# A fused decoder layer on eight cores: sample states moved head by head, their convolution in four parts, their first products in slot 0

## The chip, the cores and the metric

The kernel runs on all 8 cores of one Trainium2 chip. Each core takes one prompt of 2048 rows and 16 of the 128 decode samples; the cores do not exchange data. The time of a run is the device time of its slowest core, in microseconds. Each core has TensorE (PE: matrix products, with its weight loads shown as PEld), VectorE (DVE), ScalarE (ACT), GpSimd (POOL) and SyncE (SP, which here only issues DMAs). POOL issues DMAs too: those that convert f32 to bf16 and those that accumulate.

## The reference

One layer on prompts and on samples, then a last norm:

```python
h = rmsnorm(x, g_mix) * (1.0 + scale_m) + shift_m
q, k, v, g_ret, x_lru, g_lru = split(h @ w_in)            # 6 x 512 columns
o, s_ret = retention(rotary(q), rotary(k) * d**-0.5, v, s_ret)   # 4 heads, state 128 x 128 each
ret_out = silu(g_ret) * normalise(o)
xc, s_conv = causal_dwconv(x_lru, s_conv, w, b)           # width 4
hl, s_h = rg_lru(xc, s_h, ...)
x = x + gate_m * (concat(ret_out, hl * gelu(g_lru)) @ w_out)
h = rmsnorm(x, g_ffn) * (1.0 + scale_f) + shift_f
x = x + gate_f * ((gelu(causal_dwconv(h @ w_up_conv)) * (h @ w_up_gate)) @ w_down)
y = rmsnorm(x, g_final)                                   # modulation = silu(c) @ w_ada + b_ada
```

A sample is one row with its own states: 4 heads of 128 x 128 retention state (4 MB per core for 16 samples, read, scaled, added to and written back), three old rows of the width-4 convolution, and an LRU state.

## The kernel before

Each engine runs its own program; they are ordered by semaphores alone, so the order of the work is the order in which each engine's list was written out. A prologue loads modulation and input weights and prepares the first four row blocks. Then come 16 **slots**, `tau` = 0 to 15, one row block of 128 rows each (`pe_slot` L701, `act_slot` L1138, `dve_slot` L1487, `pool_slot` L1869, `sp_slot` L417), and then the FFN (`pe_ffn` and its counterparts) in four stages `s` = 0 to 3 of 512 rows, each with up products (22 blocks) and down products.

In a slot PE makes for its row block the products q and k (L655 with `win0`, `win1`), attention and state products (`pe_o_kv`), one column block of the LRU branch over 512 rows (`pe_L1`, L672), transposes of the normalised row block four ahead (`pe_x`, L647), of q and k (`pe_qkT`), v and the gate (L655 with `win2`, `win3`), the output projection of the block five before (`pe_O`, L801), the retention output's transposes of the block two before (`pe_retT`, into bank 6, copied out by `act_catr` L1128), background work (`pe_bg`) and the scores. `pe_fill` makes PE wait until a PSUM bank's last content is read.

The row block four or five ahead passes through one buffer `xt`: SP loads it (L410, once POOL has finished the block before), ACT squares it (`act_square`, L1074), POOL makes 1/rms (`pool_rr`), DVE scales it (`dve_scale`, L1353), POOL adds the shift (`pool_shift`, L1862), PE transposes it. Each engine has these steps in the midst of its slot's list.

**The samples' work** is spread over the slots. Their normalised row is ready before slot 0. `pe_bg` makes their products with `win0` to `win3` in slots 1 to 4 (L839, bank 3) and those of the LRU branch in slot 2 (L831, 64 small products, bank 5); ACT copies them out in `act_bg`. DVE rotates q in slot 2 and k in slot 5 (`dve_s_rope`, L1642). POOL makes the samples' convolution (`pool_s_conv`, L2000) in one piece of nine operations at the end of slot 4. In slots 10 to 13 the retention states go through one buffer `s_S` in four groups `g` of 4 samples, 1 MB each: PE reads the group against q (`pe_s_out`, L865, 32 f32 products), makes k times v per head (`pe_skv`, heads 0 and 1 in slot 10+g, 2 and 3 in slot 11+g), and DVE updates `s_S` head by head (`dve_s_state`, L1604). SP stores the whole group in slot 11+g once the fourth head is done (L490), waits for the store, loads the next group (L494), and only then loads the next row block (L410).

In slot 2 ACT's list ends: tanh of the gate, square of row block 7, the samples' copies, `act_catr` of block 0; PE's ends: `pe_bg`, `pe_retT`, scores.

The FFN's weights (bf16 from f32 in memory) use buffers that the slots free: POOL issues their loads from slot 14 on, `wdn_hi` last.

Of the kernel before, what the change touches and what calls it, by code (L numbers as in the profile page):

```python
# [820 lines left out]

def pe_bg(e, B, S, F, tau):
# [3 lines left out]
    if tau == 2:  # L826
        e.wait_ge(S["s_h"], 1)
        pe_fill(e, S, F, "5", "lg")
        for n in range(8):
            for kc in range(8):  # L830
                i = e.matmul(B["ps5"][:, n * NS:(n + 1) * NS], B["win%d" % (4 + n // 4)][:, kc, cols(n % 4)], B["s_hT"][:, kc, :],  # L831
                             start=kc == 0, stop=kc == 7)
        i.then_inc(S["full5"], 1)
    if 1 <= tau <= 4:
        j = tau - 1
        e.wait_ge(S["s_h"], 1)
        pe_fill(e, S, F, "3", "sp", j)
        for kc in range(8):
            i = e.matmul(B["ps3"][0:NS, :], B["s_hT"][:, kc, :], B["win%d" % j][:, kc, :], start=kc == 0, stop=kc == 7)  # L839
        i.then_inc(S["full3"], 1)  # L840
# [296 lines left out]
def act_slot(e, B, S, F, tau, c):  # L1137
# [23 lines left out]
    e.activation(B["sg%d" % (T % 2)][:], B["ps1"][:, :], AF.Tanh, scale=0.5).then_inc(S["tg"], 1)  # L1161
    if 1 <= tau < NT - 1:
        act_square(e, B, S, F, tau + 5, B["h"][:])
    if tau == 2:
# [2 lines left out]
    else:
        if tau >= 2:
            act_catr(e, B, S, F, tau - 2, ret_bank(tau - 2))
        act_bg(e, B, S, F, tau, c)  # L1170


def act_bg(e, B, S, F, tau, c):
    if tau == 2:
        e.wait_ge(S["full5"], F.up("5", "lg"))
        e.activation(B["s_xl"][:].rearrange("p a b -> p (a b)"), B["ps5"][:, 0:4 * NS], AF.Copy).then_inc(S["s_xl"], 1)
        e.activation(B["s_gl"][:].rearrange("p a b -> p (a b)"), B["ps5"][:, 4 * NS:8 * NS], AF.Gelu_apprx_tanh
                     ).then_inc(S["free5"], 1)
    if 1 <= tau <= 4:
        j = tau - 1  # L1180
        e.wait_ge(S["full3"], F.up("3", "sp", j))
# [1058 lines left out]
```

## Time and profile before

| | |
|---|---|
| median of 3 runs | 919.7 us (917.98 to 925.79) |
| the profiled execution, device time | 923.16 us |
| its span on the slowest core | 921.5 us (cores 915.1 to 921.5) |
| PE busy | 819.6 us, 89% of the span |
| DVE, ACT, POOL busy | 557.6, 420.8, 284.0 us |
| HBM read, written | 126.70 MB, 21.84 MB |

The profile is of one execution, on its slowest core, in microseconds from that core's first instruction. A busy PE is not PE at its peak: the durations of products overlap a little, and the same product takes longer at the lower of the two clocks. What a part is worth is read from the order of the work in its slot, and from the waits there.

### The profile page before, as it was taken

How to read it: one execution, taken by the hardware profiler on the slowest of the kernel's cores; microseconds unless marked ns; L12 is line 12 of the kernel's file. 1: busy time of each engine (PE TensorE's matmuls, PEld its weight loads, DVE VectorE, ACT ScalarE, POOL GpSimd, SP SyncE). 2: the span in 40 equal slices, each digit the busy share in tenths (PEclk: the TensorE clock that was granted, in tenths of full speed). 3: DMA queues.
4: the chain of work that ended last, by engine and by line, in shares of the span. 5: the costliest groups of instructions: out<-in, count | busy, mean ns of one | idle time of the engine just before them, and what ended most of it. 6: DMA issues, size and time to landing. Idle time of an engine off the chain costs nothing.

```text
span 921.5 us, 16131 instructions; the slowest of 8 cores (915.1 to 921.5 us)
## 1 busy us (share of the span) xinstructions
PE 819.6 (89%) x5188; PEld 410.7 (45%) x5188; DVE 557.6 (61%) x995; ACT 420.8 (46%) x711; POOL 284.0 (31%) x403
## 2 busy tenths in 40 slices
PE   0557899899989899889999599999999999999996
PEld 0533454455444444444555254444444444444442
DVE  0064788788988687884555224766337763366634
ACT  3023978687875566672233113443225433243410
POOL 4222446665575455641121141120410104200000
...
GB/s 214 171 165 174 184 177 116 92 111 164 190 138 131 174 185 177 185 177 162 204 241 192 143 72 136 23 23 2 80 142 33 24 1 73 127 99 1 1 39 77
DMA packets 52448, 111.03 MB, mean 120 GB/s; under 512 B 10336, under 2 KB 20240, under 8 KB 51088
## 3 DMA queue, kind: packets, MB, share of 16 engines
...
q8 instruction: 44, 0.72, 0.3%
...
HBM read 126.70 MB, written 21.84 MB: 161 GB/s over the span
## 4 chain that ended last, share of the span: by engine, by line
PE 61%; DMA 17%; DVE 9%; issue 5%; POOL 3%; ACT 2%; another core or an unknown queue 1%; DVEq 0%; SPq 0%; POOLq 0%; ACTq 0%
PE ps L956 17%; PE ps L930 13%; PE ps L926 13%; PE ps L655 6%; DMA sb_xr<-xp 4%; PE ps L801 4%; DMA sb_wada<-w_ada 4%; DMA sb_wdn_hi<-w_dn 4%; DMA sb_s_S<-st_ret 2%; PE ps L672 2%; PE ps L865 2%; DMA sb_xt<-x_scr 1%; DMA o_rets<-sb_s_S 1%; DMA x_scr<-sb_xr 1%; PE ps L647 1%
## 5 line engine op out<-in xcount | busy, mean ns | idle before, releaser
L930 PE MATMUL ps<-sb_hT,sb_wg 128*128 128x512 bf16 x704 | 166.3, 379 | 1.0 <-DVE sb_aT L1687 1.0
L926 PE MATMUL ps<-sb_hT,sb_wc 128*128 128x512 bf16 x704 | 166.3, 379 | 0.9 <-ACT sb_gn L1123 0.9
L1677 DVE SCALAR_TENSOR_TENSOR sb_ac<-ps,sb_vfm,sb_ac 128x511 f32<-128x511 f32 (+1 forms) x176 | 131.8, 749 | 54.0 <-ACT sb_ac L1222 37.5
L655 PE MATMUL ps<-sb_win,sb_hT 128*128 128x512 bf16 x512 | 122.5, 391 | 8.2 <-DMA sb_win<-w_in 5.9
L956 PE MATMUL ps<-sb_wdn_hi,sb_aT 128*128 128x512 bf16 x448 | 104.1, 384 | 7.6 <-DMA sb_wdn_hi<-w_dn 7.6
L930 PEld LDWEIGHTS ps<-sb_hT,sb_wg 128*128 128x128 bf16 x704 | 68.6, 98 | 84.8 <-issue 2.9
L926 PEld LDWEIGHTS ps<-sb_hT,sb_wc 128*128 128x128 bf16 x704 | 68.0, 98 | 81.0 <-issue 1.4
L1221 ACT ACTIVATE sb_ucar<-ps 128x2 f32<-128x2 f32 x88 | 15.2, 172 | 194.3 <-PE ps L926 194.1
L1862 POOL TENSOR_TENSOR sb_h<-sb_xt,sb_sh_row 128x1024 bf16<-128x1024 f32 x28 | 68.6, 2450 | 59.8 <-DVE sb_xt L1353 49.4
L1713 DVE TENSOR_TENSOR sb_yt<-ps,sb_gate_f 128x512 f32<-128x512 f32 x32 | 21.7, 690 | 105.6 <-PE ps L956 56.9
L655 PEld LDWEIGHTS ps<-sb_win,sb_hT 128*128 128x128 bf16 x512 | 49.2, 100 | 71.1 <-issue 22.7
L956 PEld LDWEIGHTS ps<-sb_wdn_hi,sb_aT 128*128 128x128 bf16 x448 | 44.2, 99 | 62.3 <-issue 10.8
L1222 ACT ACTIVATE sb_ac<-ps,sb_vfm 128x512 f32<-128x512 f32 x88 | 68.0, 773 | 0.1
L956 PE MATMUL ps<-sb_wdn_lo,sb_aT 128*128 128x512 bf16 x256 | 61.8, 385 | 3.0 <-ACT sb_f_us L1263 2.5
L672 PE MATMUL ps<-sb_hT,sb_win 128*128 128x512 bf16 x256 | 58.1, 379 | 3.3 <-DMA sb_win<-w_in 2.5
L1687 DVE TENSOR_TENSOR sb_aT<-sb_ac,ps 128x512 bf16<-128x512 f32 x88 | 59.6, 678 | 1.3 <-ACT sb_ac L1228 1.2
L1228 ACT ACTIVATE sb_ac<-sb_ac 128x512 f32<-128x512 f32 x88 | 55.3, 628 | 6.3 <-DVE sb_ac L1677 6.3
L2093 POOL TENSOR_SCALAR sb_ms<-sb_ss 128x1 f32<-128x1 f32 x16 | 3.0, 188 | 174.7 <-ACT sb_junk L1276 150.8
L1276 ACT ACTIVATE sb_junk<-sb_yt 128x1024 bf16<-128x1024 f32 x13 | 13.7, 1056 | 85.6 <-DMA sb_yt<-x_scr 51.1
L1079 ACT ACTIVATE sb_hT<-ps 128x1024 bf16<-128x1024 bf16 x32 | 33.0, 1030 | 42.8 <-PE ps L647 40.8
L1850 POOL TENSOR_SCALAR sb_ms<-sb_ss 128x1 f32<-128x1 f32 x32 | 7.8, 244 | 126.2 <-ACT sb_aT L1074 55.6
L1673 DVE TENSOR_TENSOR sb_ac<-sb_ac,sb_ubnd 128x2 f32<-128x2 f32 x66 | 10.5, 159 | 54.4 <-ACT sb_ac L1222 54.3
...
## 6 DMA issues: line engine op xcount, KB each, us to landing
...
```

Of the source, the lines that this page charges most:

```text
L655: i = e.matmul(ps, hT[:, kc, cols(T % 4)], B["win%d" % j][:, kc, :], start=kc == 0, stop=kc == 7)
L672: m = e.matmul(B["ps" + bank][:, :], B["win%d" % j][:, kc, cols(c)], hT[:, kc, :], start=kc == 0, stop=kc == 7)
L801: i = e.matmul(B["ps" + bank][:, :], lhsT, B["wout"][:, kc, cols(cb, 512)], start=kc == 0, stop=kc == 7)
L926: i = e.matmul(B["ps" + bu][:, :], wc[:, c, kc, :], B["hT0"][:, kc, :], start=kc == 0, stop=kc == 7)
L930: i = e.matmul(B["ps" + bg][:, :], wg[:, c, kc, :], B["hT0"][:, kc, :], start=kc == 0, stop=kc == 7)
L956: i = e.matmul(B["ps" + bank][:, :], B["aT"][:, m, cols(t)], wdn(B, m)[:, cols(cb, 512)], start=m == 0, stop=m == NFF - 1)
L1079: e.activation(norm_out(B, T)[:, :, cols(T % 4)], B["ps5"][:, :].bitcast(BF16).rearrange("p (k t) -> p k t", k=8), AF.Copy).then_inc(S["fr ...
L1222: e.activation(B["ac%d" % (m % 3)][:], B["ps" + bu][:, :], AF.Identity, bias=B["vfm"][:, cfb + m:cfb + m + 1], scale=B["vfm"][:, cfw + m * ...
L1228: e.activation(B["ac%d" % ((m - 1) % 3)][:], B["ac%d" % ((m - 1) % 3)][:], AF.Gelu_apprx_tanh).then_inc(S["u_gelu"], 1)
L1677: i = e.scalar_tensor_tensor(ac[:, sh:512], B["ps" + bu][:, 0:512 - sh], B["vfm"][:, o:o + 1], ac[:, sh:512], ALU.mult, ALU.add)
L1687: e.tensor_tensor(B["aT"][:, m - 1, :], B["ac%d" % ((m - 1) % 3)][:], B["ps" + bg][:, :], ALU.mult).then_inc(S["free" + bg], 1)
L1862: e.tensor_tensor(B["h"][:], B["xt"][:], B["sh_row"][:], ALU.add).then_inc(S["hh"], 1)
```

## The change

1. **States head by head.** SP stores each head of a group as soon as DVE is done with it (four stores of 256 KB, two semaphores, one for each pair of heads), and loads the next group in four loads, each pair once the pair's stores have landed. PE waits for the first pair of heads ahead of `pe_s_out`'s first product and for the second pair in its middle.
2. **Convolution in four parts.** `pool_s_conv` runs in slots 5 to 8, two or three operations each, between `pool_shift` and `pool_rs`, and no longer at the end of slot 4.
3. **First products in slot 0.** The samples' products with `win0`, `win1` and the LRU weights move from slots 1 and 2 to slot 0, ahead of the products with `win2` and `win3`, into banks 7, 4 and 5. ACT copies them there, ahead of the square of row block 5. DVE's two rotations move from slots 2 and 5 to slot 1.
4. **Slot 2's copy ahead of the square.** ACT's `act_catr` of block 0 stands ahead of the square of row block 7, and PE's `pe_retT` ahead of `pe_bg`.

```diff
 def sp_slot(e, G, B, S, F, tau):
     if tau == 10:
         e.wait_ge(S["s_prod"], 1)
-        sp_load_S(e, G, B, S, 0)
+        for half in range(2):
+            sp_load_S(e, G, B, S, 0, half)
     if 11 <= tau <= 13:
-        e.wait_ge(S["d_So"], 16 * (tau - 10))
-        sp_load_S(e, G, B, S, tau - 10)
+        for half in range(2):
+            e.wait_ge(S["d_So" + "ab"[half]], 32 * (tau - 10))
+            sp_load_S(e, G, B, S, tau - 10, half)
...
 def sp_store_S(e, G, B, S, F, g):
-    e.wait_ge(S["free4"], F.up("4", "skv", g, 3))
-    e.dma_start(out=G["o_rets"][4 * g:4 * g + 4].rearrange("b h k v -> k b h v"), in_=B["s_S"][:]).then_inc(S["d_So"], 16)
-def sp_load_S(e, G, B, S, g):
-    e.dma_start(out=B["s_S"][:], in_=G["st_ret"][4 * g:4 * g + 4].rearrange("b h k v -> k b h v")).then_inc(S["d_S"], 16)
+    for h in range(4):
+        bank = SKV_BANK[h]
+        e.wait_ge(S["free" + bank], F.up(bank, "skv", g, h))
+        e.dma_start(out=G["o_rets"][4 * g:4 * g + 4, h].rearrange("b k v -> k b v"), in_=B["s_S"][:, :, h, :]
+                    ).then_inc(S["d_So" + "ab"[h // 2]], 16)
+def sp_load_S(e, G, B, S, g, half):
+    for h in (2 * half, 2 * half + 1):
+        e.dma_start(out=B["s_S"][:, :, h, :], in_=G["st_ret"][4 * g:4 * g + 4, h].rearrange("b k v -> k b v")
+                    ).then_inc(S["d_S" + "ab"[half]], 16)
...
 def pe_slot(e, B, S, F, tau):       # slot 0
         pe_L1(e, B, S, F, 1)
+        pe_s_proj(e, B, S, F, 0)
+        pe_s_lru(e, B, S, F)
+        pe_s_proj(e, B, S, F, 1)
...
-    if tau == 2:
-        pe_bg(e, B, S, F, tau)
-        pe_retT(e, B, S, F, 0, ret_bank(0))
-    else:
-        if tau >= 2:
-            pe_retT(e, B, S, F, tau - 2, ret_bank(tau - 2))
-        pe_bg(e, B, S, F, tau)
+    if tau >= 2:
+        pe_retT(e, B, S, F, tau - 2, ret_bank(tau - 2))
+    pe_bg(e, B, S, F, tau)
...
+SP_BANK = ["7", "4", "3", "3"]
+def pe_s_proj(e, B, S, F, j):       # the products and copies themselves as before
+    bank = SP_BANK[j]
...
 def pe_s_out(e, B, S, F, g):
-    e.wait_ge(S["d_S"], 16 * (g + 1))
     for h in range(4):
+        if h % 2 == 0:
+            e.wait_ge(S["d_S" + "ab"[h // 2]], 32 * (g + 1))
...
 def act_slot(e, B, S, F, tau, c):   # slot 0
         act_L1(e, B, S, F, 1)
+        act_s_proj(e, B, S, F, 0)
+        act_s_lru(e, B, S, F)
+        act_s_proj(e, B, S, F, 1)
         act_square(e, B, S, F, 5, B["h"][:])
...
+    if tau == 2:
+        act_catr(e, B, S, F, 0, ret_bank(0))
     if 1 <= tau < NT - 1:
         act_square(e, B, S, F, tau + 5, B["h"][:])
-    if tau == 2:
-        act_bg(e, B, S, F, tau, c)
-        act_catr(e, B, S, F, 0, ret_bank(0))
...
 def dve_slot(e, B, S, F, tau, c):
         dve_kv(e, B, S, F, tau - 1, c)
+    if tau == 1:
+        for j in range(2):
+            dve_s_rope(e, B, S, F, j, c)
...
-    if tau == 2:
-        dve_s_rope(e, B, S, F, 0, c)
-    if tau == 5:
-        dve_s_rope(e, B, S, F, 1, c)
...
 def pool_slot(e, G, B, S, F, tau, c):
+    if 5 <= tau <= 8:
+        pool_s_conv(e, B, S, tau - 5, c)
     if tau >= 1:
         pool_rs(e, B, S, F, tau - 1, c)
...
 def pool_bg(e, G, B, S, F, tau, c):
-    if tau == 4:
-        pool_s_conv(e, B, S, c)
     if tau == 14:
-        e.wait_ge(S["d_So"], 64)
+        e.wait_ge(S["d_Soa"], 128)
+        e.wait_ge(S["d_Sob"], 128)
```

## Rows read from the trace of the kernel before

**Rows 1.** Windows: us, PE, PEld, DVE, ACT, POOL busy, clock, DMA share, GB/s

```profile
160.00:183.70 23.70, 19.66 (x137) 9.88 (x138) 18.62 (x37) 14.80 (x22) 16.04 (x27) 0.93 0.50 96
183.70:201.40 17.70, 17.42 (x134) 9.23 (x134) 15.34 (x32) 14.76 (x22) 9.74 (x15) 1.00 0.47 120
...
400.40:520.00 119.60, 107.53 (x883) 54.93 (x881) 62.08 (x102) 39.42 (x83) 23.06 (x27) 0.99 1.07 190
...
565.00:643.00 78.00, 78.00 (x375) 36.46 (x373) 53.67 (x94) 33.94 (x74) 9.07 (x11) 1.00 0.10 28
```

**Rows 2.** Waits of PE: total us, times, longest us

```profile
PE ps L956 <- DMA sb_wdn_hi<-w_dn: 7.6, 1, 7.6
...
PE ps L865 <- DMA sb_s_S<-st_ret: 4.8, 2, 3.7
```

**Rows 3.** Timeline of PE, slots 0 to 3: start, us, operation [idle before, releaser]

```profile
81.27 1.89 PE L655 MATMUL ps<-sb_win,sb_hT 128*128 128x512 bf16 x8 [1.10 <-DMA sb_win<-w_in]
87.93 3.21 PE L655 MATMUL ps<-sb_win,sb_hT 128*128 128x512 bf16 x8 [4.77 <-DMA sb_win<-w_in]
...
119.09 1.79 PE L831 MATMUL ps<-sb_s_hT,sb_win 128*128 128x16 bf16 x64 [0.50 <-ACT sb_hT L1079]
120.81 3.08 PE L839 MATMUL ps<-sb_win,sb_s_hT 128*16 128x512 bf16 x8
...
125.72 3.61 PE L655 MATMUL ps<-sb_win,sb_hT 128*128 128x512 bf16 x16
```

**Rows 4.** Timeline of ACT, slots 0 and 2: the squares of blocks 5 and 7

```profile
80.99 1.08 ACT L1074 ACTIVATE sb_h<-sb_xt 128x1024 bf16<-128x1024 f32 x1
...
121.10 1.06 ACT L1074 ACTIVATE sb_h<-sb_xt 128x1024 bf16<-128x1024 f32 x1 [1.18 <-DMA sb_xt<-xp]
```

**Rows 5.** Timeline of DVE, slots 1 to 3: gap, q rotation, next block's scaling

```profile
98.33 0.06 DVE L1362 MEMSET sb_u<- 128x1 f32 x1 [3.18 <-ACT sb_u L1102]
...
120.72 0.41 DVE L1648 TENSOR_TENSOR sb_s_m<-sb_s_proj,sb_s_rot 16x256 f32<-16x256 f32 x1
...
122.59 0.41 DVE L1654 TENSOR_TENSOR sb_s_proj<-sb_s_m,sb_s_m 16x256 f32<-16x256 f32 x1
...
126.91 1.28 DVE L1353 SCALAR_TENSOR_TENSOR sb_xt<-sb_xt,sb_rstd,sb_gs_row 128x1024 f32<-128x1024 f32 x1
```

**Rows 6.** Timeline of POOL, slots 4 to 6: convolution's first and last operation, what follows

```profile
161.57 0.30 POOL L2004 TENSOR_TENSOR sb_s_xc<-sb_s_xl,sb_vfm 128x64 f32<-128x64 f32 x1
...
165.82 0.24 POOL L2012 CAST sb_s_xcb<-sb_s_xc 128x64 bf16<-128x64 f32 x1
...
168.79 2.33 POOL L1862 TENSOR_TENSOR sb_h<-sb_xt,sb_sh_row 128x1024 bf16<-128x1024 f32 x1
...
193.04 1.03 POOL L1940 TENSOR_TENSOR sb_rs<-sb_vpe,sb_nhalf 128x4 f32<-128x4 f32 x1 [3.33 <-DVE sb_vpe L1430]
```

**Rows 7.** Timeline of PE, slot 5: row block 9's transposes and the products after them

```profile
171.37 0.61 PE L647 MATMUL ps<-sb_identb,sb_h 128*128 128x128 bf16 x8 [3.54 <-POOL sb_h L1862]
...
172.26 5.30 PE L655 MATMUL ps<-sb_win,sb_hT 128*128 128x512 bf16 x16
```

**Rows 8.** Timeline of DVE, slots 10 and 11: updates of heads 0 and 1

```profile
281.14 1.29 DVE L1604 SCALAR_TENSOR_TENSOR sb_s_S<-sb_s_S,ps 128x512 f32<-128x512 f32 x2 [0.62 <-DVE sb_s_proj L1594]
```

**Rows 9.** Timeline of SP, slot 11: start and duration of each issue

```profile
284.89 0.40 SPq L490 DMA_DIRECT2D o_rets<-sb_s_S  x1
291.47 0.72 SPq L494 DMA_DIRECT2D sb_s_S<-st_ret  x1
292.35 2.63 SPq L410 DMA_DIRECT2D sb_xt<-x_scr  x1
```

**Rows 10.** Timeline of PE: states' products of slots 11 and 12, slot 14's stall

```profile
302.11 5.32 PE L865 MATMUL ps<-sb_s_S,sb_s_QM 128*16 128x128 f32 x32 [3.68 <-DMA sb_s_S<-st_ret]
...
326.98 3.65 PE L865 MATMUL ps<-sb_s_S,sb_s_QM 128*16 128x128 f32 x32 [0.20 <-issue]
...
377.54 0.59 PE L683 MATMUL ps<-sb_xcb,sb_wi 128*128 128x512 bf16 x1 [2.93 <-ACT sb_catr L1133]
```

**Rows 11.** Timeline of ACT, slot 11: square of block 16 and the copy behind it

```profile
303.69 1.06 ACT L1074 ACTIVATE sb_h<-sb_xt 128x1024 bf16<-128x1024 f32 x1 [2.47 <-DMA sb_xt<-x_scr]
...
304.74 0.58 ACT L1133 ACTIVATE sb_catr<-ps 128x512 bf16<-128x512 bf16 x1
```

More of the change, by code:

```diff
@@ L100 @@
        "d_w0", "d_w1", "d_w2", "d_w3", "d_wri", "d_wout"] + ["d_win%d" % j for j in range(6)]
-    + ["d_acc0", "d_acc1", "d_x1st0", "d_x1st1", "d_xr0", "d_xr1", "d_xr2", "d_xr3", "d_x1r", "d_out", "d_outT", "d_S", "d_So"]
+    + ["d_acc0", "d_acc1", "d_x1st0", "d_x1st1", "d_xr0", "d_xr1", "d_xr2", "d_xr3", "d_x1r", "d_out", "d_outT", "d_Sa", "d_Sb", "d_Soa", "d_Sob"]
     + ["identb", "sp", "cst", "scT", "mods", "gsmh", "row", "sq", "rr", "hs", "h0", "hh", "rs_in", "rs", "ret", "rot", "tg", "sqr",
@@ L819, in pe_sum, with pe_s_lru @@
     i.then_inc(S["full" + bank], 1)
+SP_BANK = ["7", "4", "3", "3"]
+def pe_s_proj(e, B, S, F, j):
+    bank = SP_BANK[j]
+    e.wait_ge(S["s_h"], 1)
+    e.wait_ge(S["d_win%d" % j], 16)
+    pe_fill(e, S, F, bank, "sp", j)
+    for kc in range(8):
+        i = e.matmul(B["ps" + bank][0:NS, :], B["s_hT"][:, kc, :], B["win%d" % j][:, kc, :], start=kc == 0, stop=kc == 7)
+    i.then_inc(S["full" + bank], 1)
+def pe_s_lru(e, B, S, F):
+    e.wait_ge(S["s_h"], 1)
+    pe_fill(e, S, F, "5", "lg")
+    for n in range(8):
+        for kc in range(8):
+            i = e.matmul(B["ps5"][:, n * NS:(n + 1) * NS], B["win%d" % (4 + n // 4)][:, kc, cols(n % 4)], B["s_hT"][:, kc, :],
+                         start=kc == 0, stop=kc == 7)
+    i.then_inc(S["full5"], 1)
 def pe_bg(e, B, S, F, tau):
@@ L825, in pe_bg @@
         pe_ada(e, B, S, F, ADA_SLOT[tau])
-    if tau == 2:
[L827 to L840, printed above, removed]
+    if tau in (3, 4):
+        pe_s_proj(e, B, S, F, tau - 1)
     if tau == 9:
@@ L1161, in act_slot, with act_s_proj, act_s_lru @@
     e.activation(B["sg%d" % (T % 2)][:], B["ps1"][:, :], AF.Tanh, scale=0.5).then_inc(S["tg"], 1)
+    if tau == 2:
+        act_catr(e, B, S, F, 0, ret_bank(0))
     if 1 <= tau < NT - 1:
         act_square(e, B, S, F, tau + 5, B["h"][:])
-    if tau == 2:
-        act_bg(e, B, S, F, tau, c)
-        act_catr(e, B, S, F, 0, ret_bank(0))
[L1167 to L1170, printed above, removed]
-def act_bg(e, B, S, F, tau, c):
[L1174 to L1181, printed above, removed]
-        e.activation(B["s_proj"][:, cols(j, 512)], B["ps3"][0:NS, :], AF.Copy).then_inc(S["free3"], 1)
+    if tau >= 3:
+        act_catr(e, B, S, F, tau - 2, ret_bank(tau - 2))
+    act_bg(e, B, S, F, tau, c)
+def act_s_proj(e, B, S, F, j):
+    bank = SP_BANK[j]
+    e.wait_ge(S["full" + bank], F.up(bank, "sp", j))
+    e.activation(B["s_proj"][:, cols(j, 512)], B["ps" + bank][0:NS, :], AF.Copy).then_inc(S["free" + bank], 1)
+def act_s_lru(e, B, S, F):
+    e.wait_ge(S["full5"], F.up("5", "lg"))
+    e.activation(B["s_xl"][:].rearrange("p a b -> p (a b)"), B["ps5"][:, 0:4 * NS], AF.Copy).then_inc(S["s_xl"], 1)
+    e.activation(B["s_gl"][:].rearrange("p a b -> p (a b)"), B["ps5"][:, 4 * NS:8 * NS], AF.Gelu_apprx_tanh
+                 ).then_inc(S["free5"], 1)
+def act_bg(e, B, S, F, tau, c):
+    if tau in (3, 4):
+        act_s_proj(e, B, S, F, tau - 1)
     if tau == 8:
@@ L1517, in dve_slot @@
         dve_fin(e, B, S, F, tau - 1, c)
-    if tau == 2:
-        dve_s_rope(e, B, S, F, 0, c)
-    if tau == 5:
-        dve_s_rope(e, B, S, F, 1, c)
     if tau in BG_EARLY:
@@ L1643, in dve_s_rope @@
     e.wait_ge(S["d_rot"], 16)
-    e.wait_ge(S["free3"], F.up("3", "sp", j))
+    e.wait_ge(S["free" + SP_BANK[j]], F.up(SP_BANK[j], "sp", j))
     x = h4(B["s_proj"][:, cols(j, 512)])
@@ L1976, in pool_bg @@
         e.tensor_tensor(B["s_rs4"][:], B["s_vpe"][:], B["nhalf"][0:NS, 0:4], ALU.pow).then_inc(S["s_pow"], 1)
-        e.wait_ge(S["d_So"], 64)
+        e.wait_ge(S["d_Soa"], 128)
+        e.wait_ge(S["d_Sob"], 128)
         pool_load_up_kind(e, G, B, S, 4, "c", "w_upc")
@@ L1997, in pool_s_masks, with pool_s_conv @@
     i.then_inc(S["s_vg"], 1)
-def pool_s_conv(e, B, S, c):
+def pool_s_conv(e, B, S, part, c):
     w = V(B, "clw").rearrange("p (c k) -> p c k", k=4)
-    e.wait_ge(S["d_sst"], 32)
-    e.wait_ge(S["s_xl"], 1)
-    n = c(e.tensor_tensor(B["s_xc"][:], B["s_xl"][:], over(w[:, :, 3], NS), ALU.mult))
-    e.wait_ge(S["pool"], n)
-    n = c(e.tensor_tensor(B["s_xc"][:], B["s_xc"][:], over(V(B, "clb"), NS), ALU.add))
-    for k in range(3):
-        c(e.tensor_tensor(B["s_a"][:], B["s_cl"][:, :, k, :], over(w[:, :, k], NS), ALU.mult))
-        e.wait_ge(S["pool"], c.n)
-        n = c(e.tensor_tensor(B["s_xc"][:], B["s_xc"][:], B["s_a"][:], ALU.add))
+    if part == 0:
+        e.wait_ge(S["d_sst"], 32)
+        e.wait_ge(S["s_xl"], 1)
+        n = c(e.tensor_tensor(B["s_xc"][:], B["s_xl"][:], over(w[:, :, 3], NS), ALU.mult))
+        e.wait_ge(S["pool"], n)
+        c(e.tensor_tensor(B["s_xc"][:], B["s_xc"][:], over(V(B, "clb"), NS), ALU.add))
+        return
+    k = part - 1
+    e.wait_ge(S["pool"], c.n)
+    n = c(e.tensor_tensor(B["s_a"][:], B["s_cl"][:, :, k, :], over(w[:, :, k], NS), ALU.mult))
+    e.wait_ge(S["pool"], n)
+    n = c(e.tensor_tensor(B["s_xc"][:], B["s_xc"][:], B["s_a"][:], ALU.add))
+    if k == 2:
         e.wait_ge(S["pool"], n)
-    e.tensor_copy(B["s_xcb"][:], B["s_xc"][:]).then_inc(S["s_xc"], 1)
+        e.tensor_copy(B["s_xcb"][:], B["s_xc"][:]).then_inc(S["s_xc"], 1)
 def pool_load_up(e, G, B, S, k):
```

## The prediction

> **What bounds the kernel now.** I read the mean shares first, then the waits of PE, then each engine's timeline slot by slot, because a share over the whole span mixes stages with different limits. In an FFN stage PE is simply full: 78.00 us of work in a window of 78.00 us, at the full clock (2.4 GHz) [rows 1]. Nothing of the change lies there, so what the change can win must come from the slots and be carried through the FFN as an earlier start. The first FFN stage is the doubtful link: its DMA share is 1.07 (all engines taken), PE works 107.53 of 119.60 us [rows 1], and once waits 7.6 us for the last weights [rows 2].
>
> In the slots PE has work most of the time, but its list is in order, so one late input holds everything behind it. Four such places touch the change. In slot 0 PE waits 4.77 us for `win3`, and the eight products after that pause take 3.21 us where the same eight took 1.89 us at 81.27: the lower clock [rows 3]. In slot 2 the samples' products sit between PE and the next row block [rows 3]. In slot 5 PE waits 3.54 us for POOL's `h`, which is late, and the sixteen products behind take 5.30 us where 3.61 is usual [rows 3, 7]; slot 5 lasts 23.70 us, slot 6, with the same main work, 17.70 [rows 1]. In slot 11 PE waits 3.68 us for the retention states and their products then take 5.32 us instead of 3.65 [rows 10].
>
> **Part 3, slot 0 and slot 1.** The moved products are 64 small ones (1.79 us) and two sets of eight (1.89 us each at the full clock): 5.6 us of PE work [rows 3]. They stand between the LRU products and the products with `win2`, that is in a stretch where PE waits 1.10 us, works 1.89 and waits 4.77 us: 7.8 us until `win3` is there at 87.93 [rows 3]. 5.6 + 1.89 = 7.5 us fit in. So the work itself costs nothing, as long as `win3` is the cover; if the products ran at the lower clock, as the one in slot 2 did (3.08 us), they would overrun by about 2 us. In return PE has no pause of 4.77 us any more and the last eight products should take 1.89 instead of 3.21 us: **1.3 us gained** at slot 0's end.
>
> ACT's square of block 5 now waits behind the three copies: from 80.99 [rows 4] to about 86. Behind it hang POOL's 1/rms, DVE's scaling (1.28 us) [rows 5], POOL's shift (2.33 us) [rows 6], the transposes of block 5 in slot 1, and SP's load of block 6. 86 + 1.1 + about 1 + 1.3 + 2.3 = 91.7, while slot 0's products ended at 87.93 + 3.21 = 91.14 and other work of slot 1 comes first: just in time. DVE gets two rotations in slot 1; one runs from 120.72 to 123.00, 2.3 us in six operations, so 4.6 us for both, into a gap of 3.18 us [rows 5]. They overhang by 1.4 us. Behind them are the LRU scan and the mask of slot 1's scores, and those wait for ACT's end of the slot anyway, I think. Bounds for slots 0 and 1: a loss of 1.4 us to a gain of 1.3.
>
> **Parts 3 and 4, slot 2.** What leaves PE's list ahead of row block 3 is 0.50 us of waiting, 1.79 and 3.08 us of products, so PE could start the q and k of block 3 4.9 us before 125.72 [rows 3]. DVE loses one rotation, 2.3 us [rows 5]. ACT's copy moves ahead of the square and out of the way of PE's second LRU product; but the square itself still waits for a row block that came 1.18 us late [rows 4], and DVE's scaling at 126.91 [rows 5] hangs on that square. So the gain lies between 2.3 us (DVE's alone) and 4.9 us (PE's); nearer the second, with the late load off: 4.9 - 1.2 = **3.7 us**.
>
> **Part 2, slot 5.** The nine operations run from 161.57 to 166.06, 4.5 us [rows 6]. Right behind them on POOL are the load of modulation weights, `catl` and the shift that makes `h` at 168.79 [rows 6], for which PE waits [rows 7]. Without them `h` comes 4.5 us earlier, the 3.54 us go, and the products behind run at 3.61: 3.54 + 5.30 - 3.61 = **5.2 us**, within the 6.0 us that slots 5 and 6 differ by [rows 1]. DVE's second rotation also leaves slot 5, not needed for this. The four parts cost about 4.5/4 = 1.1 us each in slots 5 to 8, ahead of `pool_rs`. They are hidden by POOL's idle time there, 3.33 us in slot 6 waiting for DVE [rows 6]. Without that cover all 4.5 us would be late for `pool_rs`, then ACT's normalisation, then the bank that PE's scores need: the lower bound is 5.2 - 4.5 = 0.7 us. I take 5.2.
>
> **Part 1, slots 11 to 14.** Before, the store is issued at 284.89, when the fourth head is done; it takes 6.6 us until the load at 291.47, and the load 10.6 us until 302.11 [rows 9, 10]. Now heads 0 and 1, done at 282.4 [rows 8], are stored 2.5 us earlier, and their load can run while heads 2 and 3 are stored. PE wants the first pair at 302.11 - 3.68 = 298.4, the second 1.8 us later. With halves of the old durations the second pair is there at 284.89 + 3.3 + 5.3 = 293.5, at the worst at 302.1. So the wait goes and the products take 3.65 us: they end at 302.1, not at 307.4, 5.3 us earlier.
>
> What is late next: the second k-times-v product needs bank 6, which ACT's copy frees at 305.32, behind a square that waited 2.47 us for row block 16 [rows 11]. That load is issued right behind the states' load, at 292.35 [rows 9], and landed at 303.69, after 11.3 us. SP's waits for the two pairs now stand before it; the row block's table, x1's store and the modulation rows stand behind it on SP. It moves up with the second pair's load, by 0 to 3.3 us (half the store), and ACT can take it from 303.69 - 2.47 = 301.2 on. If it is there by then, the copy ends 2.47 us earlier, at 302.9: the gain is 307.4 - 302.9 = **4.6 us** (rounded up). If it isn't, 307.4 - 305.3 = 2.1 us. I take 4.6, since 11.3 us of transfer are ready to start up to 3.3 us earlier and 2.5 are wanted.
>
> Slot 10's load and slot 12's products had no wait of note (0.20 us) [rows 10]. The other wait for states is 4.8 - 3.7 = 1.1 us [rows 2]; the same copy holds part of it: **0.6 us** (0 to 1.1). In slot 14 PE waits 2.93 us for that copy [rows 10]; the last group's store is half gone by then, so the row load behind it may come earlier: **1.0 us** (0 to 2.9). POOL's wait for the stores at slot 14's end holds a weight load; the stores don't end later, so I count nothing.
>
> A rule that speaks against part 1: in the Trainium skill, page "DMA: Bandwidth & Descriptors", section "Anatomy of one DMA — SWDGE (gpsimd) path", a DMA costs about 2.0 us fixed plus its bytes at 436 GB/s. By it (an estimate) eight transfers of 256 KB take 8 x 2.6 = 20.8 us one after the other, two of 1 MB 8.8 us: 12 us lost per group instead of a gain, if they did not overlap. This case's own store of 1 MB took 6.6 us, more than the rule's 4.4, and rows 9 to 11 show two loads of one queue in flight together, so I count on overlap.
>
> **The sum.** 1.3 + 3.7 + 5.2 + 4.6 + 0.6 + 1.0 = 16.4 us. With every bound at its worst 0.9 + 0.7 + 2.1 = 3.7 us, at its best 6.2 + 5.2 + 5.3 + 1.1 + 2.9 = 20.7. The profiled execution took 923.16 us (span 921.5), 3.5 above the median; it would come to 906.8. Against the median, 919.7 - 16.4 = **903.3 us**.
>
> **The rivals.**
> A. The FFN's weights absorb the gain. For it: DMA share 1.07 in the first stage and the 7.6 us wait [rows 1, 2]. If the stream's end were fixed, that wait would grow from 7.6 to some 24 us and the time stay at about 919. Against it: the loads start only as buffers come free in slots 14 and 15, so the stream should move with the slots. Chance 0.10.
> B. A new wait takes the old one's place. If row block 16 lands no earlier, slots 11 to 14 give 2.1 us instead of 6.2: 907.4. If slots 0 to 2 give nothing (late block 5 and 6, rotations on DVE's path): 919.7 - 11.4 = 908.3. For it: both chains fit by a microsecond only. Both together: 912.4. Chance of one or both 0.20.
> C. Slower: the halves go one after the other, each as slow as the whole. First pair's store 282.4 + 6.6 = 289.0, second 295.6, first load 299.6, second 299.6 + 10.6 = 310.2 instead of 302.1: 8.1 us worse, with the row load behind it, in slots 11, 12 and 13: 24.3. Parts 2 to 4 still give 10.2: 919.7 + 14.1 = 933.8. It decides from 3.4 us per group on. Against it: the row load issued 0.9 us behind the states' load landed 1.6 us behind it [rows 9 to 11], so time goes with the bytes. Chance 0.06.
>
> **How the numbers follow.** The forecast (899 to 908) has 0.64, the rest is A, B and C. About 1%, 9.2 us, is what a measurement here can tell from no change. Faster by more than that, under 910.5, are the forecast and three quarters of B: 0.79; within 1%: the rest of B and A: 0.15; slower 0.06. The range leaves out A and C, some 0.16, and a little at the fast end: 897 to 914.
>
> **What would show it.** Right: block 3's q and k at about 121 instead of 125.72; slot 5 near 17.7 us; no PE wait for `s_S`, and its products at 3.65 us in slot 11; every later stage earlier by 16 us. Wrong: PE waiting for POOL's `h` in slot 1 or for `rs` in slots 5 to 8; a longer wait for `s_S` or `xt` in slots 11 to 13; a wait for `wdn_hi` well above 7.6 us.

## The result, and the profile after

The changed kernel took 910.05 us (median of 4 runs, 909.66 to 913.03), the kernel before, beside it, 919.42 (917.98 to 925.79). The ratio is 0.989 (95% interval 0.9865 to 0.9916): 9.4 us faster, where 16.4 were forecast. 910.05 lies outside the forecast's own 899 to 908 and inside the range of 897 to 914, which was drawn wide enough for rival B. The two profiled executions differ by more, 923.16 and 910.25. On the chips of the experiments below some cores of many executions had a mean granted clock near 0.95 and took some 13 us (the changed kernel) or 20 us (the kernel before) longer, in 10 of 12 executions of the changed kernel in experiment 6 and in 11 of the 22 before beside them.

Waits of PE in the changed kernel, on its slowest core, 6 (engine, line, releaser: total us, times, longest), for [rows 2]:

```profile
PE ps L974 <- DMA sb_wdn_hi<-w_dn: 6.5, 1, 6.5
PE ps L655 <- POOL sb_h L1886: 6.3, 6, 1.5
PE ps L974 <- DMA sb_wdn_lo<-w_dn: 4.3, 1, 4.3
PE ps L691 <- ACT sb_catr L1151: 4.2, 4, 1.7
```

The wait for the states is gone. The last down weights are waited for 10.8 us in sum, on the same core of the profile before 9.9 us, in a stage that starts 13 us earlier (mean of the cores; 8.6 us against the second profile of before, below).

Its timeline of PE (core 6), slots 0 to 3 and slot 11, for [rows 3, 10]:

```profile
79.77 1.77 PE L847 MATMUL ps<-sb_s_hT,sb_win 128*128 128x16 bf16 x64
81.47 1.89 PE L838 MATMUL ps<-sb_win,sb_s_hT 128*16 128x512 bf16 x8
...
85.50 1.89 PE L663 MATMUL ps<-sb_win,sb_hT 128*128 128x512 bf16 x8 [0.30 <-DMA sb_win<-w_in]
...
90.39 0.61 PE L655 MATMUL ps<-sb_identb,sb_h 128*128 128x128 bf16 x8 [1.17 <-POOL sb_h L1886]
...
116.92 0.38 PE L691 MATMUL ps<-sb_xcb,sb_wi 128*128 128x512 bf16 x1 [1.71 <-ACT sb_catr L1151]
117.36 3.61 PE L663 MATMUL ps<-sb_win,sb_hT 128*128 128x512 bf16 x16
...
126.25 0.61 PE L655 MATMUL ps<-sb_identb,sb_h 128*128 128x128 bf16 x8 [1.15 <-POOL sb_h L1886]
...
287.31 3.65 PE L883 MATMUL ps<-sb_s_S,sb_s_QM 128*16 128x128 f32 x32 [0.64 <-ACT sb_hT L1097]
```

The moved products fill the wait for `win3` (4.77 us before, 0.30 now), block 3's q and k start at 117.36 (on core 2, which the rows of before come from, at 119.37) instead of 125.72, and the states' products wait for ACT's copy only. Two waits for POOL's `h` are new, in slot 1 (90.39) and in slot 3 (126.25); on the cores of before there is none at either place. Windows of slots 5 and 6 (us, then busy time of PE, PEld, DVE, ACT, POOL, clock, DMA share, GB/s), for [rows 1]:

```profile
153.10:172.50 19.40, 17.82 (x135) 9.42 (x136) 16.76 (x32) 14.75 (x22) 13.48 (x21) 1.00 0.59 115
172.50:190.20 17.70, 17.19 (x134) 9.34 (x136) 15.35 (x31) 14.76 (x22) 11.42 (x17) 1.00 0.48 120
```

And SP's issues in slot 11, for [rows 9]:

```profile
270.14 3.36 SPq L495 DMA_DIRECT2D o_rets<-sb_s_S  x4
273.60 5.42 SPq L501 DMA_DIRECT2D sb_s_S<-st_ret  x4
279.17 0.68 SPq L411 DMA_DIRECT2D sb_xt<-x_scr  x1
```

Four stores and four loads are issued within 9 us. The row block's load follows 9.0 us behind the first store; before it came 7.5 us behind the only one, which itself stood later in the slot.

### The profile page after: what moved, and what is told of

It reads as the page before. It is cut to its first block, busy times and chain, and to the rows that moved or that the text cites. A ratio compares the mean times of both kernels' runs of the same rounds, so it can differ in the third digit from the quotient of the medians.

```text
span 908.6 us, 16092 instructions; the slowest of 8 cores (901.6 to 908.6 us)
## 1 busy us (share of the span) xinstructions
PE 810.1 (89%) x5103; PEld 409.6 (45%) x5188; DVE 561.6 (62%) x995; ACT 420.6 (46%) x711; POOL 285.4 (31%) x403
## 3 DMA queue, kind: packets, MB, share of 16 engines
q1 hardware_dynamic: 39072, 56.80, 20.2%
## 4 chain that ended last, share of the span: by engine, by line
PE 65%; DVE 12%; DMA 8%; issue 7%; POOL 3%; ACT 2%; SPq 2%; DVEq 1%; POOLq 0%; ACTq 0%; another core or an unknown queue 0%
PE ps L948 16%; PE ps L944 15%; PE ps L974 13%; PE ps L663 7%; PE ps L808 4%; DMA sb_wada<-w_ada 4%; PE ps L680 2%; PE ps L883 2%; DMA sb_xt<-x_scr 1%; SPq L558 1%; DVE sb_m L1412 1%; DMA sb_xt<-xp 1%; PE ps L1032 1%; POOL sb_h L1886 1%; DVE sb_xt L1378 1%
## 5 line engine op out<-in xcount | busy, mean ns | idle before, releaser
L944 PE MATMUL ps<-sb_hT,sb_wc 128*128 128x512 bf16 x682 | 163.8, 379 | 3.3 <-ACT sb_gn L1141 1.1
L663 PE MATMUL ps<-sb_win,sb_hT 128*128 128x512 bf16 x489 | 115.6, 388 | 4.5 <-issue 1.7
L1737 DVE TENSOR_TENSOR sb_yt<-ps,sb_gate_f 128x512 f32<-128x512 f32 x32 | 21.6, 689 | 104.6 <-PE ps L974 56.7
L1378 DVE SCALAR_TENSOR_TENSOR sb_xt<-sb_xt,sb_rstd,sb_gs_row 128x1024 f32<-128x1024 f32 x28 | 43.2, 1543 | 12.0 <-POOL sb_rstd L1876 12.0
```

Source lines behind the costliest of these rows:

```text
L663: i = e.matmul(ps, hT[:, kc, cols(T % 4)], B["win%d" % j][:, kc, :], start=kc == 0, stop=kc == 7)
L944: i = e.matmul(B["ps" + bu][:, :], wc[:, c, kc, :], B["hT0"][:, kc, :], start=kc == 0, stop=kc == 7)
L1378: e.scalar_tensor_tensor(x[:], x[:], B["rstd"][:, T % 4:T % 4 + 1], B["gs_row"][:], ALU.mult, ALU.mult).then_inc(S["hs"], 1)
```

## Where the forecast and the measurement part

The forecast was read from core 2, the slowest of the profiled execution. On that very core the gain between the two profiles is 16.4 us (921.5 to 905.1); that it meets the forecast to a tenth is luck, as the rows below differ by up to 1.3 us and cancel. On the mean of all cores, against a second profile of the kernel before (experiment 5), it is 7.2. From the first instructions of each stage on PE, core by core (us gained, a minus is a loss):

```
stage                   forecast  core 2, first profile  mean of 8 cores, second profile
slots 0, 1                  1.3          1.9                      0.5
slot 2                      3.7          4.4                      3.9
slot 3                      0           -1.3                     -1.5
slot 4                      0            0.6                      0.1
slot 5                      5.2          4.2                      4.2
slots 6 to 10               0            0.7                      0.1
slot 11                     4.6          4.7                      0.7
slots 12, 13                0.6          0.9                      0.8
slots 14, 15                1.0          0.8                     -0.1
FFN                         0           -0.5                     -1.4
sum                        16.4         16.4                      7.2
```

(The last column's parts are rounded.)

The two rows that differ most are slot 11 and slot 3, where a loss came that was not forecast; together they are 5.4 of the 9.2 us. The experiments ask about both, about slot 5, and about the single parts. The table has the median span of the cores with a mean granted clock above 0.975 (their number in brackets), against the kernel before in the same call; differences of separate calls (e1 to e4, e5 to e8, e9 to e11, e12) compare with one another only roughly, as the kernel before itself moves by 3 us:

```
kernel                                      span        before       difference
e1  part 1 alone                            908.7 (66)  911.5 (234)   -2.8
e2  part 2 alone                            910.4 (93)  911.5         -1.1
e3  parts 3 and 4 alone                     909.8 (88)  911.5         -1.7
e4  changed, shift first in slots 2, 3      902.2 (76)  911.5         -9.3
e6  changed                                 903.2 (64)  911.7 (154)   -8.5
e7  part 2 and k's rotation moved           907.8 (18)  911.7         -3.9
e8  changed, shift first in slots 2 to 5    901.7 (74)  911.7        -10.0
e9  e8 with filler products                 902.6 (28)  914.6 (124)  -12.0
e10 changed, pieces of 128 KB               905.0 (64)  914.6         -9.6
e11 changed, part 1 undone                  908.5 (48)  914.6         -6.1
e12 changed with filler products            902.3 (60)  911.8 (96)    -9.5
```

Over whole runs, by the slowest of all cores, the ratios to before are 0.992 (0.9878 to 0.9963) for e4, 0.9974 (0.9919 to 1.0029) for e6, 0.9991 (0.9949 to 1.0034) for e8, 0.9938 (0.9913 to 0.9963) for e9, 0.9929 (0.9893 to 0.9965) for e10, 0.9923 (0.9902 to 0.9943) for e11 and 1.0001 (0.9988 to 1.0014) for e12. By this measure e6, e8 and e12 cannot be told from no change.

## The single parts (experiments 1 to 3)

Each is the kernel before with the hunks of the diff above that belong to its part, and no others.

> The kernel before with part 1 alone (states stored and loaded head by head). Theory of the prediction: slots 11 to 14 give 6.2 us, 919.4 - 6.2 = 913.2. Theory of the eight cores: the trace of before shows the wait in slot 11 on cores 1, 2, 4, 5 and 6 (17.5 to 20.0 us from slot 11's first q product to the states' products) and none on cores 0, 3 and 7 (16.4 to 16.7), and cores 0 and 7 lose some 3 us in slots 12 and 13 instead; the time is that of the slowest core, so about 3 us, 916.4, with 16.5 us in that stretch on every core. Rival (the first FFN stage absorbs it): the FFN starts 3 to 6 us earlier, the first down product does not, 919. Rival (the halves in series, each as slow as the whole): 8.1 us slower per group, above 930.

> The kernel before with part 2 alone (the convolution in four parts in slots 5 to 8). Theory of the prediction: slot 5 gives 5.2 us and lasts about 18.5 instead of 23.7, 914.2. Theory of the eight cores: this stall is in one program order that is alike on all cores, so all of them gain the 4.3 us by which slot 5 is shorter in the changed kernel (23.7 to 19.4), 915.1; what is missing of 5.2 is then a second wait in slot 5, that stays. Rival (the parts are late for pool_rs in slots 5 to 8): those slots grow by up to 1.1 us each and half or more of the gain is gone, 917 or later. Rival (absorbed by the FFN): FFN start 4 to 5 us earlier, first down product not, 919.

> The kernel before with parts 3 and 4 alone (first products and copies in slot 0, rotations in slot 1, slot 2's copy ahead of the square). Theory of the prediction: 1.3 + 3.7 = 5.0 us, 914.4, and nothing of it lost in slot 3. Second theory: block 3's q and k start 6.4 us earlier, but slot 3 gives 1.4 back or more, because DVE's scalings in slots 2 and 3 now start while POOL issues loads and writes, and take 3.07 instead of 1.28 us, so POOL's h comes late: 4 to 5 us at slot 4, and the same at the end if the FFN takes nothing. Rival (rotations in slot 1 and the late square of block 5 hold slot 1): slots 0 and 1 give nothing, 916.4.

Ratios to before: 0.9986 (0.9939 to 1.0034), 0.9989 (0.997 to 1.0007) and 0.9985 (0.9963 to 1.0007), each too small to tell from no change alone; the spans give 2.8, 1.1 and 1.7 us. Part 1 does what the second theory said: seven of eight cores have 16.6 us from slot 11's second half of q and k up to the states' products, and 3.65 in them (core 7, with a mean granted clock of 0.951, has 18.3 and 3.65). Part 2 gains less than either theory, since slot 5 stays at 20.9 us (median; 20.2 to 21.1) and slot 6 takes 18.4 (mean) instead of 17.7. With part 3, block 3's q and k come earlier (slot 2 takes 19.3 us instead of 22.8) and slot 3 takes 18.4 instead of 16.9, on all cores. The three sum to 5.6 us, but the whole gives 8.5.

## Why part 2 needs part 3 (experiments 2, 6 and 7)

> The changed kernel once more, beside the single parts' chip and runs of before. If the gains of the parts add, it is faster than before by the sum of what e1 to e3 gave (0.14% + 0.11% + 0.15% of 917.5 = 3.7 us): 913.8. If parts 2 and 3 need one another (the k rotation of part 3 leaves slot 5, where part 2 alone still has PE waiting 1.92 us for DVE and slot 6 0.8 us longer), the whole gives more than the sum, about 8 to 9 us: 909.

> The kernel before with part 2, and of part 3 only that DVE's rotation of the samples' k leaves slot 5 (it stands in slot 3). If that rotation is what kept slot 5 at 20.9 and slot 6 at 18.4 us with part 2 alone, they take 19.4 and 17.6 us now on every core, as in the changed kernel, and PE's wait of 1.92 us for DVE's modT in slot 5 is below 0.7; slot 3 may grow by up to 2.3 us, DVE's six operations. If the other moved products or copies did it, slot 5 stays at 20 to 21 us.

```diff
 def dve_slot(e, B, S, F, tau, c):     # e7: before + part 2, and
-    if tau == 5:
+    if tau == 3:
         dve_s_rope(e, B, S, F, 1, c)
```

Timelines of e2, slot 5: DVE, then PE (in full, the six operations of the rotation run from 172.91 to 175.2):

```profile
172.91 0.41 DVE L1648 TENSOR_TENSOR sb_s_m<-sb_s_proj,sb_s_rot 16x256 f32<-16x256 f32 x1
...
174.78 0.40 DVE L1654 TENSOR_TENSOR sb_s_proj<-sb_s_m,sb_s_m 16x256 f32<-16x256 f32 x1
...
175.72 0.21 DVE L1334 TENSOR_TENSOR sb_modT<-ps,sb_vfm 128x68 f32<-128x68 f32 x1
```

```profile
176.08 0.38 PE L681 MATMUL ps<-sb_xcb,sb_wr 128*128 128x512 bf16 x1 [1.92 <-DVE sb_modT L1334]
```

And PE of e7 there:

```profile
174.61 0.38 PE L681 MATMUL ps<-sb_xcb,sb_wr 128*128 128x512 bf16 x1 [0.41 <-DVE sb_modT L1334]
```

In DVE's list `modT` stands right behind the rotation, and PE's gate product waits for it. With the convolution gone this is what ends slot 5 last. Moving the rotation alone brings slot 5 to 19.3 or 19.4 us and slot 6 to 17.6 to 17.8 on every core, and the gain from 1.1 to 3.9 us (18 cores of three executions). The slots say the same more directly: in slots 4 to 6 the changed kernel gains 4.3 us over the second profile of before, part 2 alone 1.9, and parts 3 and 4 alone lose 0.4 (means of the cores). The excess, 2.8 us, is about the 2.9 by which the whole exceeds the sum of its parts. Of it e7 shows 1.4 us in these slots, since slot 4 grows by 0.9 us there, which the move of the rotation to slot 3 may explain; where the rest of e7's larger span gain comes from is not shown. The four parts of the convolution cost PE nothing: slots 6 to 9 of the changed kernel are as long as before (17.6, 18.4, 18.0 and 18.7 us).

## Slot 11: a stall that comes and goes (experiments 5, 10 and 11)

> The kernel before once more, for a second profiled execution. If the first one (923.2 us, cores 915.1 to 921.5) is what this kernel does, slot 11 again holds five of the eight cores for 1.1 to 5.2 us and the FFN takes 522.6 us from its first product to the end. If that execution was a slow one of many, with its long loads of 1 MB (the longest of each core landed after 8.0 to 10.3 us) falling in slot 11, the cores come out at 910 to 913, slot 11's stall falls on other cores or other slots, and slots 0 to 9, whose stalls are set by the order of the program, are as they were: 23.7 us for slot 5, 22.4 for slot 2.

The second profile took 917.48 us (cores 906.8 to 915.8). From slot 11's second half of q and k to the end of the states' products, cores 0 to 7 in order:

```
before, first profile     20.1 24.6 24.9 20.1 23.5 25.0 22.8 20.3
before, second profile    20.1 21.5 20.5 20.6 21.5 21.0 21.3 20.9
changed kernel            20.2 20.2 20.2 20.2 20.2 20.2 20.2 20.2
```

PE of the slowest core (6) of that second profile, for [rows 10]:

```profile
296.32 3.65 PE L865 MATMUL ps<-sb_s_S,sb_s_QM 128*16 128x128 f32 x32 [1.69 <-DMA sb_s_S<-st_ret]
```

The load of 1 MB landed after 6.4 to 10.3 us over the cores of the first profile, 6.3 to 9.7 in the second; core 2's longest, 10.3, is that of slot 11. From the store's issue in slot 11 to the landing of the load behind it 13.3 to 17.3 us passed in the first profile and 13.2 to 15.1 in the second, and PE waited for about what exceeds 13.2: store and load both set the stall. A long wait can cost twice: behind waits of 2.2 to 4.1 us the products of the first profile ran at the lower clock and took 4.95 to 5.32 us. No length of the wait separates the two: core 6 of the first profile took 5.32 us after a wait of 1.57, core 6 of the second 3.65 after 1.69 and core 1 after 1.94.

> The changed kernel with part 1 undone (1 MB stores and loads). If part 1 is worth what the first profile's slowest core showed (slot 11 4.6, slots 12 to 14 1.6), 6.2 us slower than the changed kernel: 909.4 on cores at full clock (903.2 for the changed kernel). If the stall differs from core to core and from execution to execution, as the second profile of before shows (slot 11: 0 to 1.5 us, against 0 to 5.2 in the first), about 2.9 us slower, what part 1 alone gave: 906.1, with slot 11's stretch spread over 16.4 to 20 us among the cores.

```diff
 def pe_s_out(e, B, S, F, g):          # e11: changed kernel, part 1 as before
+    e.wait_ge(S["d_S"], 16 * (g + 1))
     for h in range(4):
-        if h % 2 == 0:
-            e.wait_ge(S["d_S" + "ab"[h // 2]], 32 * (g + 1))
```

6.1 us under before instead of 8.5, so part 1 is worth some 2.4 us in the whole (the two were run on different chips) and 2.8 alone. The traces agree: from slot 10's products with the states to slot 13's e11 takes 69.8 to 73.4 us (mean 71.5), the changed kernel 68.7 on every core. The same stretch of slot 11 spreads again, 20.1 to 21.6 us, the second theory's case. What head by head removes is mostly the spread.

> The changed kernel with each head's store and load cut in two again: 8 stores and 8 loads of 128 KB a group in place of 4 and 4 of 256 KB. If transfers of a queue overlap, as the prediction took it, the bytes set the time and slots 11 to 13 stay at 16.5, 3.3, 18.7 and 22.7 us on every core with no PE wait for the states; SP's issues, some 0.4 to 0.7 us each, grow by 8 x 0.5 = 4 us a group and the row block's load behind them comes as much later, which may cost slot 11 to 13 up to 1 us each through ACT's square. If each transfer paid its fixed part one after the other (2.4 us, the shortest landing of a store of 256 KB, times 16), the second pair would land some 38 us after the first store, 20 us after PE wants it: 15 to 20 us per group, above 950 us.

```diff
 def sp_store_S(e, G, B, S, F, g):     # e10: each head in two; sp_load_S alike, waits doubled
-        e.dma_start(out=G["o_rets"][4 * g:4 * g + 4, h]...
+        for b in (0, 2):
+            e.dma_start(out=G["o_rets"][4 * g + b:4 * g + b + 2, h]...
```

One line each of the stores and loads, from issue to landing, first of the changed kernel (core 6, 256 KB), then of e10 (core 0, 128 KB):

```profile
L495 SPq DMA_DIRECT2D o_rets<-sb_s_S x16: 372/378/399, 270.1 to 340.9; - x16
DMA to landing us min/median/max: 2.4/2.7/12.6
...
L501 SPq DMA_DIRECT2D sb_s_S<-st_ret x16: 368/511/1452, 246.8 to 323.3; - x16
DMA to landing us min/median/max: 2.9/6.1/8.1
```

```profile
L496 SPq DMA_DIRECT2D o_rets<-sb_s_S x32: 372/457/553, 271.4 to 343.3; - x32
DMA to landing us min/median/max: 1.9/2.0/12.9
...
L503 SPq DMA_DIRECT2D sb_s_S<-st_ret x32: 397/470/1622, 248.0 to 326.7; - x32
DMA to landing us min/median/max: 2.4/4.3/6.5
```

Sixteen transfers a group cost hardly more time than eight: slot 11 as before the cut, no wait for the states, only slot 12 longer on three cores, by 0.4, 0.9 and 1.5 us. They overlap, and rival C is out. A store of 1 MB landed after 5.9 us (median of core 2), one of 256 KB after 2.7, one of 128 KB after 2.0, so a part near 1.3 us doesn't shrink with the bytes (an estimate: the second 128 KB add 0.7 us, so 1.4 of the 2.7 go with the bytes; by it 1 MB would take 6.9 us, where 5.9 were measured). By the fit that the Trainium skill gives for DMAs issued by GpSimd ("DMA: Bandwidth & Descriptors", "Anatomy of one DMA — SWDGE (gpsimd) path"), 256 KB take 2.6 us and 1 MB 4.4 (estimates). For these stores, which SP issues, the trace agrees at 256 KB (2.7) and not at 1 MB (5.9); and the sum of eight such terms is not what a group takes.

## Slot 3: the price of a pause moves on (experiments 4, 8, 9 and 12)

The first suspicion was DVE. Its timeline in the changed kernel, slot 3 (core 6), and POOL's beside it:

```profile
120.37 3.07 DVE L1378 SCALAR_TENSOR_TENSOR sb_xt<-sb_xt,sb_rstd,sb_gs_row 128x1024 f32<-128x1024 f32 x1 [1.28 <-POOL sb_rstd L1876]
```

```profile
120.20 0.84 POOL L1861 DMA_DIRECT2D sb_wada<-w_ada  x1
121.07 1.28 POOL L1952 TENSOR_TENSOR sb_catl<-sb_xc,sb_gl 128x512 bf16<-128x512 f32 x1
123.64 2.36 POOL L1886 TENSOR_TENSOR sb_h<-sb_xt,sb_sh_row 128x1024 bf16<-128x1024 f32 x1 [1.30 <-DVE sb_xt L1378]
```

The scaling takes 3.07 us instead of 1.28 [rows 5] and ends 1.09 us after POOL's `catl`; `h`, made behind it, is what PE waits for at 126.25. (Slot 2's scaling takes as long, but did so before, 3.09 us. Slot 5's is new too: 3.08 us, before 1.29.) The Trainium skill ("SBUF — State Buffer", "SBUF: two separate sides") says that DVE operations with two SBUF inputs and POOL operations that read SBUF share a port pair as an exclusive lock, which whichever starts first holds for its whole instruction while the other fully blocks. The trace agrees on the blocking; on the order it does not, by the recorded starts, as the scaling's record starts 0.70 us before `catl`'s.

> The changed kernel, but in slots 2 and 3 POOL makes the shift and then catl ahead of issuing the load of modulation weights. If POOL's load and catl, at work on the same data memory while DVE scales, are what makes the scaling 3.07 instead of 1.28 us and PE's waits for POOL's h of 0.82 and 1.15 us: the scalings in slots 2 and 3 take 1.3 us again, h comes 1.8 us earlier, slot 3 loses its 1.4 us, 910.1 - 1.4 to 2 = 908.1 to 908.7. If the scaling is slow for another reason (ACT's square, DMA traffic), it stays at about 3 us and the time at 910. If catl, made later, is late for PE's output products or the scan, slots 2 and 3 grow: above 911.

```diff
 def pool_slot(e, G, B, S, F, tau, c):  # e4: (2, 3); e8: (2, 3, 4, 5)
+    if tau in (2, 3):
+        pool_shift(e, B, S, F, tau + 4)
+        pool_cat(e, B, S, F, tau - 2)
+        pool_load_ada(e, G, B, S, F, ADA_LOAD[tau])
```

> The changed kernel with POOL's shift ahead of catl and of the load of modulation weights in slots 2 to 5, not in 2 and 3 alone. In the run with 2 and 3 alone the collision of DVE's scaling with POOL was gone there and stood in slots 4 and 5 (scaling 1.27 beside a catl of 2.20 us; scaling 3.08 beside a load's issue and a catl). If each such collision is worth 0.4 to 1.2 us of PE's wait, slots 3 to 5 shrink by 1 to 2 us in sum, 906 to 907. If nothing hangs on them any more, the same time as with slots 2 and 3 alone, 907.8.

The scalings in slots 2 and 3 take 1.28 us and slot 2 is 0.4 us shorter, but slot 3 stays at 18.1 us (e4) and 18.7 (e8; medians): `h` comes in time and the slot is no shorter. In e8 slot 5 is 0.6 us shorter, where its scaling collided too. So the theory of the collision alone falls. What came in its place is the clock: slot 3's sixteen q and k products take 4.7 to 6.3 us on seven cores of e4 and 4.8 to 6.3 on all eight of e8. Timeline of PE in e8 (core 0) and its clock in the window (last columns: clock, DMA share, GB/s):

```profile
117.25 0.59 PE L691 MATMUL ps<-sb_xcb,sb_wi 128*128 128x512 bf16 x1 [1.09 <-ACT sb_catr L1151]
117.69 6.30 PE L663 MATMUL ps<-sb_win,sb_hT 128*128 128x512 bf16 x16
```

```profile
117.70:128.80 11.10, 11.10 (x61) 5.24 (x61) 6.41 (x11) 7.89 (x11) 5.10 (x5) 0.75 0.63 113
```

Before (second profile, core 3), the lower clock had met the samples' products of slot 2, and the q and k behind were at full clock:

```profile
119.26 3.25 PE L839 MATMUL ps<-sb_win,sb_s_hT 128*16 128x512 bf16 x8
...
124.34 3.61 PE L655 MATMUL ps<-sb_win,sb_hT 128*128 128x512 bf16 x16
```

PE pauses several times at the end of slot 2, and what runs next can pay at the lower of the two clocks (1.2 GHz for part of a stretch; the granted clock of the window is 0.75). With the samples' products gone, the next are the sixteen of q and k. To test whether the pause is what does it:

> The changed kernel with the shift first in slots 2 to 5 (as e8), and eight products of win0 with itself into the idle bank 3 at the head of slot 3, three ahead of the LRU gates' products and five between them, where PE waits for catr. They compute nothing that is used. In e8 slot 3's sixteen q and k products run at the lower clock (6.30 us on core 0, granted clock 0.75 in that stretch) and slot 3 takes 17.9 to 19.5 us where 16.9 is usual. If the pauses ahead of them are the cause, the sixteen take 3.61 us again on most cores, slot 3 comes to 17.0, the head of it grows by 0.7 at most, and the kernel gains about 1 us over e8 on cores at full clock (901.7 to 900.7). If the lower clock there has another cause, slot 3 stays at 18 to 19 and the filler costs its 1 us: 902.7.

```diff
+def pe_filler(e, B, S, F, n):
+    e.wait_ge(S["free3"], F.up("3", "L1", 2))
+    for k in range(n):
+        e.matmul(B["ps3"][:, :], B["win0"][:, k, cols(0)], B["win0"][:, k, :], start=True, stop=True)
 def pe_L2(e, B, S, F, i):              # where i == 2: 3 ahead of the first product, 5 ahead of the second
```

Timeline of PE in e9, core 0, and the window:

```profile
114.53 1.24 PE L687 MATMUL ps<-sb_win 128*128 128x512 bf16 x5
115.77 0.38 PE L701 MATMUL ps<-sb_xcb,sb_wi 128*128 128x512 bf16 x1
116.28 3.61 PE L663 MATMUL ps<-sb_win,sb_hT 128*128 128x512 bf16 x16
```

```profile
116.30:124.70 8.40, 8.35 (x59) 4.61 (x60) 6.35 (x11) 7.83 (x11) 5.11 (x5) 1.00 0.76 146
```

Products whose result nobody reads bring the sixteen back to 3.61 us and slot 3 to 17.0 us (17.0 to 17.6 over the cores; 17.9 to 19.5 in e8). So filling the pause is enough to keep the clock up in what follows. That the pause alone is enough to lose it is not shown: in the changed kernel PE pauses 1.1 to 1.7 us ahead of the same products on every core (116.92 above), and on seven cores they run at 3.61 us. e9 has the largest difference to its own before, 12.0 us; 2.0 us more than e8's 10.0 fits the 1.6 us of slot 3, though the two ran in different calls.

> The changed kernel with e9's eight idle products at the head of slot 3, but POOL's order as in the changed kernel. If slot 3's extra 1.6 us has two causes that stand in for one another (the lower clock in the sixteen q and k products where h comes in time, POOL's late h where the clock stays up), the sixteen take 3.61 us on every core, but PE waits 0.4 to 1.3 us for POOL's h on every core, and slot 3 takes 17.6 to 18.6 us. If the lower clock alone is the cause, slot 3 comes to 17.0 us as in e9; if the late h alone, it stays at 18.4.

PE's wait for POOL's `h` in slot 3 of e12, core 1:

```profile
PE ps L655 <- POOL sb_h L1896: 1.1, 1, 1.1
```

In the changed kernel seven cores have the sixteen at full clock and wait 0.4 to 1.2 us for `h`; core 3 doesn't wait for `h`, and its sixteen take 5.3 us. With the filler the sixteen take 3.61 us on all eight cores, six wait 0.3 to 1.1 us for `h`, and slot 3 takes 17.6 to 18.9 us. So the loss has two causes that stand in for one another, and only both cures together (e9) take it away. (The two cores of e12 without that wait still take 17.6 us: the scaling is slow there too, and PE waits 0.4 us for the rotation that DVE makes behind it.) The gain of 9.5 us against 8.5 is too small to tell.

## Why the prediction was right or wrong

- **Slots 0 and 1 (1.3).** The cover held in part: the products ran in the wait for `win3`. The mean gain is 0.5 us; on core 2 it was 1.9. In the second profile of before the products with `win3` start at 84.5 us (median), in the changed one at 85.6, as the moved products overrun the shorter wait; slot 1 then gains 1.5. "Just in time" for block 5 failed: PE waits 1.0 to 1.5 us for POOL's `h` in slot 1 on every core, one of the prediction's own signs of being wrong.
- **Slot 2 (3.7).** 3.9 came, for a sum that was short: its three terms (0.50, 1.79, 3.08) are 5.4 us and not 4.9, which less 1.2 is 4.2. What failed is the step behind it: "PE could start the q and k of block 3 4.9 us before" was followed by nothing, as if they would still take 3.61 us with `h` in time. Slot 3 gave 1.5 back, by the lower clock or POOL's late `h`, which the earlier scaling, now beside POOL's issue and `catl`, brought. The text had put a price on the lower clock in slots 0, 5 and 11, but not asked where it goes when the work behind a pause is taken out.
- **Slot 5 (5.2).** 4.2 came. "DVE's second rotation also leaves slot 5, not needed for this" was wrong: without that move slot 5 stays at 20.9 us. With it slot 5 takes 19.4 and not the 17.7 named; 0.6 us of the 1.0 that is missing from the gain is the collision of its scaling with POOL, which e8 takes away. The four parts are hidden, as said.
- **Slot 11 (4.6).** The mis-sized term. The mechanism was right (states early, products at 3.65 us, row block 16 in time for ACT, which no longer waits), and so was the size for the core it was read from, 4.7; the mean of the second profile gives 0.7. One execution's rows were taken for the kernel's, though the spans of its cores differed by 6.4 us and the median lay 3.5 below it. By e11, some 2.4 to 2.8 us is what part 1 is worth, where 6.2 were counted for slots 11 to 14.
- **Slots 12 to 14.** 0.8 for 0.6, then nothing for 1.0.
- **Rivals.** A didn't happen as priced: the waits for `wdn_hi` and `wdn_lo` together are 4.0 to 11.1 us over the cores, against 7.6 to 11.1 in the first profile and 4.8 to 7.1 in the second, not some 24, and the FFN moves up with the slots. A microsecond or two lost there is not ruled out. The FFN's loss of 1.4 in the table is within what its stage scatters from execution to execution (medians of 518.5 to 522.6 us from its first product to the end in the profiles up to e8). B happened in part: a new wait came in slot 1, and a larger loss where none was looked for, in slot 3. C is out by e10.

What stays open: why the load of 1 MB takes 6.4 us one time and 10.3 another (no run varied what else uses the memory then), and what decides whether the products behind a pause run at the lower clock.
